# Two blocks at the head of each MLP section multiplied as residual and branch apart

**Profile.** How to read it: one execution, slowest core, us unless ns; L and a number is a source line. 1 busy time by engine, 2 the same in 40 slices (tenths; PEclk the granted TensorE clock), 3 DMA queues, 4 the chain that set the end, 5 groups by cost and what they waited for, 6 DMA issues and landing times.

```text
span 3040.1 us, 47054 instructions
## 1 busy us (share of the span) xinstructions
PE 3016.0 (99%) x17482; PEld 2643.5 (87%) x17482; DVE 2167.3 (71%) x2878; ACT 1464.6 (48%) x1834; POOL 289.7 (10%) x191
## 2 busy tenths in 40 slices
PE   8999999999999999999999999999999999999999
PEld 7888888888888888888888888888888888888888
DVE  6776765767666686776856666676789865889764
ACT  5334544434334565555533334344666645666544
POOL 0003300000000410004100000002300004200003
PEclk9999999999999999999999999999999999999999
DMA  6555455555555544445455555555444445444435
GB/s 259 190 179 194 166 187 187 193 186 187 193 184 189 180 170 177 171 175 181 173 187 193 186 187 179 197 190 194 168 165 166 158 147 185 175 167 152 163 145 191
DMA packets 77430, 548.44 MB, mean 180 GB/s; under 512 B 8576, under 2 KB 9088, under 8 KB 11520
## 3 DMA queue, kind: packets, MB, share of 16 engines
q1 hardware_dynamic: 77312, 546.81, 49.9%
HBM read 544.68 MB, written 2.10 MB: 180 GB/s over the span
## 4 chain that ended last, share of the span: by engine, by line
PE 46%; DVE 4%; issue 1%; ACT 1%; DMA 0%; DVEq 0%; POOL 0%; SPq 0%
PE acc L314 26%; PE acc L321 14%; DVE w_low L1350 1%; PE acc L827 1%; PE score L534 1%; PE acc L352 1%; PE acc L834 1%; PE acc L362 0%; DVE y L1366 0%; PE head_out L563 0%; PE acc L391 0%; ACT swapped L1035 0%; PE acc L380 0%; PE score L542 0%; DVE prob L1550 0%
## 5 line engine op out<-in xcount | busy, mean ns | idle before, releaser
L910 ACT ACTIVATE w_high<-raw 128x2048 fp32r<-128x2048 f32 x511 | 975.6, 1910 | 1099.1 <-DMA raw<-stream 1098.4
L1350 DVE TENSOR_TENSOR w_low<-raw,w_high 128x2048 fp32r<-128x2048 f32 (+1 forms) x509 | 1163.4, 2286 | 137.1 <-ACT w_high L910 134.1
L314 PE MATMUL acc<-xs,w_high 128*128 128x512 f32 x4444 | 1095.5, 394 | 0.8 <-ACT w_high L910 0.6
L314 PEld LDWEIGHTS acc<-xs,w_high 128*128 128x128 f32 x4444 | 815.0, 189 | 167.2 <-issue 7.6
L314 PE MATMUL acc<-inner,w_high 128*128 128x512 f32 x2880 | 692.8, 391 | 0.0
L314 PEld LDWEIGHTS acc<-inner,w_high 128*128 128x128 f32 x2880 | 527.9, 188 | 101.6 <-issue 0.7
L321 PEld LDWEIGHTS acc<-xs,w_low 128*128 128x128 f32 x4450 | 578.1, 191 | 21.3
L321 PE MATMUL acc<-xs,w_low 128*128 128x256 f32 x4450 | 593.0, 283 | 0.0
L1366 DVE TENSOR_REDUCE y<-acc 128x256 f32<-128x512 f32 x374 | 258.1, 690 | 415.9 <-PE acc L321 410.4
L321 PEld LDWEIGHTS acc<-inner,w_low 128*128 128x128 f32 x2976 | 382.2, 191 | 15.1
L321 PE MATMUL acc<-inner,w_low 128*128 128x256 f32 x2976 | 386.7, 282 | 0.0
(11 more groups left out here) (197 smaller groups left out, 1621.2 us busy)
## 6 DMA issues: line engine op xcount, KB each, us to landing
raw<-stream SPq DMA_DIRECT2D x514, 1024.0 KB, 4.8
out<-finished SPq DMA_DIRECT2D x8, 256.0 KB, 2.0
h<-x_t SPq DMA_DIRECT2D x3, 512.0 KB, 10.6
consts<-tables SPq DMA_DIRECT2D x1, 960.0 KB, 16.7
h<-x_t SPq DMA_DIRECT2D x2, 256.0 KB, 4.3
raw<-stream SPq DMA_DIRECT2D x2, 256.0 KB, 4.7
raw<-stream SPq DMA_DIRECT2D x1, 512.0 KB, 7.0
branch<-w_spatial SPq DMA_DIRECT2D x1, 512.0 KB, 17.5
```

What stands on the lines that cost most here:

```text
L314: nc.tensor.matmul(acc[s if bank is None else bank][:, :], w_high[:, s, kt * P:(kt + 1) * P], x[:, kt, :, :], start=(kt == first_of[0]), s ...
L910: nc.scalar.activation(w_high[:, s, 0:units * P], raw[:, s, 0:units * P], ACT.Copy)\
L1350: V.tensor_tensor(w_low[:, s, 0:units * P], raw[:, s, 0:units * P], w_high[:, s, 0:units * P], ALU.subtract).then_inc(low_ready, 1)
```

**Timings so far.**

- Median of 3 runs: 3042.98 us
- Profiled execution: 3041.83 us, span 3040.1 us
- TensorE (PE) busy: 3016.0 us, 99% of the span
- VectorE (DVE) busy: 2167.3 us, 71%
- ScalarE (ACT) busy: 1464.6 us, 48%
- GpSimd (POOL) busy: 289.7 us, 10%
- Granted TensorE clock, mean: 0.998 of full speed

**Reference program.**

```python
def rmsnorm(x, g):
    y = x * rsqrt(mean(x * x, axis=-1) + 1e-6)
    return y * g

h = h + rmsnorm(mix, norm_mix_post[layer])              # mix: the sublayer before
f = square(relu(rmsnorm(h, norm_mlp_pre[layer]) @ w_up[layer])) @ w_down[layer]
h = h + rmsnorm(f, norm_mlp_post[layer])
```

**Change tried.** The blocks 0 and 1 of the MLP sections' first three chunks are multiplied before the norm is known: the old `h` straight into the chunk's bank (`residual`), the branch into three halves of the `score` banks (`added`). VectorE multiplies the latter by the post-norm's scale, which is kept as a row in `scale_pre` (`scale_part`), and adds them to the chunks' bank sums (`add_part`). The norm updates the blocks in the order 2 to 15, then 0 and 1. The fourth chunk runs in that order and takes the statistics in between; the spread of the new root moves into the fifth chunk. The preparation of the four input parts (`parts_high`, `parts_low`) is that of the attention sections. Conversions of the next weights are placed anew on ScalarE and VectorE.

```diff
-            def product_first(c, n):
...
+            def three_first(c, n, r, k):
+                pe.wait_ge(high_ready, c + 3)
+                pe.wait_ge(low_ready, c + 3)
+                pe.wait_ge(summed, c - 1)
+                pe.wait_ge(sem("part_ready"), 2 * PARTED * (k + 1))
+                def residual(a):
+                    first_of[0] = 0
+                    for s in range(3):
+                        high_unit(s, a, xs)
+                        low_unit(s, a, xs, False)
+                def added(a, chunks):
+                    for s in chunks:
+                        to = score[s // 2][:, s % 2 * TOKENS:(s % 2 + 1) * TOKENS]
+                        for i, (part, w) in enumerate(((0, w_high), (0, w_low), (1, w_high))):
+                            mm = nc.tensor.matmul(to, w[:, s, a * P:(a + 1) * P], xs[:, KB - PARTED + a, part, :],
+                                                  start=(a == 0 and i == 0 and s % 2 == 0),
+                                                  stop=(a == PARTED - 1 and i == 2), skip_group_check=True)
+                    return mm
+                residual(0)
+                added(0, (0,))
+                last_square(n - 1)
+                added(0, (1, 2))
+                residual(1)
+                spread(r)
+                added(1, (0, 1, 2)).then_inc(sem("parts_done"), 1)
+                first_of[0] = None
+                come = KB * n - PARTED
+                pe.wait_ge(sem("xs_high"), come + PARTED + 1)
...
+                for kt in range(PARTED + 1, KB):
+                    pe.wait_ge(sem("xs_ready"), come + kt + 1)
+                    for s in range(3):
+                        high_unit(s, kt, xs)
+                        mm = low_unit(s, kt, xs, kt == KB - 1)
...
-                        product_first(c, n)
-                        product(c + 3, 3, xs, hooks={STAT_AT: lambda: stat_pre(n, n), SPREAD_AT: lambda: spread(r)})
-                    with pe.Fori(int(first), KB // 4) as i:
+                        three_first(c, n, r - 1, k)
+                        product(c + 3, 3, xs, order=list(range(PARTED, KB)) + list(range(PARTED)),
+                                hooks={0: updated, 1: lambda: stat_pre(n, n)})
+                        for s in range(4):
+                            product(c + 4 + s, s, xs, hooks={SPREAD_AT: lambda: spread(r)} if s == 0 else None)
+                    with pe.Fori(2 * int(first), KB // 4) as i:
...
-                for i, (b, width) in enumerate(NORM_GROUPS if k is None else PARTED_GROUPS):
+                for i, (b, width) in enumerate(PARTED_GROUPS):
...
+                        if not attention:
+                            dve.wait_ge(summed, c - 1)
+                            V.tensor_copy(unused, acc[3][:, 0:TB]).then_inc(summed, 1)
+                            V.tensor_copy(scale_pre[:, :], extra[:, 0:TOKENS]).then_inc(sem("post_row_kept"), 1)
                         low(c + 3, 3)
...
+            def scale_part(s, k):
+                half = score[s // 2][:, s % 2 * TOKENS:(s % 2 + 1) * TOKENS]
+                dve.wait_ge(sem("parts_done"), k + 1)
+                dve.wait_ge(sem("post_row_kept"), k // 2 + 1)
+                V.tensor_tensor(half, half, scale_pre[:, :], ALU.mult).then_inc(sem("part_scaled"), 1)
+            def add_part(c, s, k):
...
+                V.tensor_tensor(y[:, s % 2, :], y[:, s % 2, :], half, ALU.add).then_inc(sem("part_added"), 1)
-            def norm_scale(r, sd, copied):
+            def three_sums(c, r, sd, copied, k):
                 mean(r, D, NORM_EPS, "stat_done", sd + 1)
+                for s in range(2):
+                    sum_halves(c + s, s)
+                    scale_part(s, k)
+                    add_part(c, s, k)
+                ahead(c + 1, 1)
+                scale_part(2, k)
+                ahead(c + 2, 2)
+                dve.wait_ge(sem("part_scaled"), 3 * (k // 2) + 3)
                 scale_out(r, copied, scale_pre[:, :])
```

More of the change, by code:

```diff
@@ L80 @@
 MASKED = -1e30
-NORM_GROUPS = [(0, 1), (1, 1)] + [(b, 2) for b in range(2, KB, 2)]
-STAT_AT, SPREAD_AT = 0, 6
+SPREAD_AT = 8
 PARTED = 2
+ATTENTION = (1, 3, 4)
 PARTED_GROUPS = [(2, 1), (3, 1)] + [(b, 2) for b in range(4, KB, 2)] + [(0, 2)]
@@ L476, in last_square @@
                 column_sums(sq[:, 1, :], False, True).then_inc(sem("square_added"), 1)
-            def stat_post(m, r):
-                last_square(m)
-                spread(r)
             def parted(c, n, a, k, n_token, bank):
@@ L519, in wide_first @@
                 wide_product(c + 3, 3, 3, xs, bank, xs_base=KB * n - PARTED)
+            def three_first(c, n, r, k):
[27 more added lines that the diff above has]
+                for s in range(3):
+                    nc.tensor.matmul(acc[s][:, 0:TOKENS], w_high[:, s, PARTED * P:(PARTED + 1) * P], xs[:, PARTED, 0, :],
+                                     start=False, stop=False, skip_group_check=True)
+                    low_unit(s, PARTED, xs, False)
+                pe.wait_ge(sem("xs_ready"), come + PARTED + 1)
+                for s in range(3):
+                    nc.tensor.matmul(acc[s][:, TOKENS:], w_high[:, s, PARTED * P:(PARTED + 1) * P], xs[:, PARTED, 1, :],
+                                     start=False, stop=False, skip_group_check=True)
+                for kt in range(PARTED + 1, KB):
+                    pe.wait_ge(sem("xs_ready"), come + kt + 1)
+                    for s in range(3):
+                        high_unit(s, kt, xs)
+                        mm = low_unit(s, kt, xs, kt == KB - 1)
+                        if kt == KB - 1:
+                            mm.then_inc(product_done, 1)
@@ L581, in out_section, with mlp_section, updated @@
                 last_products(c0 + KB - 4, m)
-            def mlp_section(c0, split0, n, r, m):
+            def mlp_section(c0, split0, n, r, m, k):
+                def updated():
+                    pe.wait_ge(sem("xs_ready"), KB * (n + 1))
                 def quarter(q, first, last):
@@ L650, in _ @@
             out_section(C_OUT0, 0, 2, 0, order=[b for j in range(A_BLOCKS) for b in (A_BLOCKS + j, j)])
-            stat_post(0, 1)
-            mlp_section(C_MLP0, 16, 1, 2, 1)
+            mlp_section(C_MLP0, 16, 1, 2, 1, 0)
             def dilated_scores(hd):
@@ L666, in _ @@
                 if i == 0:
-                    wide_first(c, 2, 4, 2 - off, 0, 0)
+                    wide_first(c, 2, 4, 2 - off, ATTENTION[0], 0)
                 else:
@@ L698, in _ @@
                 36: lambda: turn_prob(hd, hd % 2), 41: lambda: dilated_weigh(hd)})
-            stat_post(2, 5)
-            mlp_section(C_MLP1, 96, 3, 6, 3)
+            mlp_section(C_MLP1, 96, 3, 6, 3, 2)
             for l in range(LAYERS):
@@ L724, in diff_weigh @@
                     weigh(u0 + 2 * hd, 0, v_four[:, :, hd * P:(hd + 1) * P], o0 + hd, four=HEADS // 4 + l, count=2)
-                wide_first(c0, 4 + l, r0, 0, 1 + l, u0)
+                wide_first(c0, 4 + l, r0, 0, ATTENTION[1 + l], u0)
                 for hd in range(DA_HEADS):
@@ L924, in input_high, with norm_input @@
                                      scale=column(G_PRE + KB * n + b)).then_inc(sem("xs_high"), 1)
-            def norm_input(n, c, k=None):
-                order = list(range(KB)) if k is None else list(range(PARTED, KB)) + list(range(PARTED))
+            def norm_input(n, c, k):
+                order = list(range(PARTED, KB)) + list(range(PARTED))
                 for i, b in enumerate(order):
-                    if k is not None and b == KB - KT_WIDE:
+                    if b == KB - KT_WIDE:
                         high(c + 3, 3)
-                    if k is not None and b == 0:
+                    if k in ATTENTION and b == 0:
                         high(c + 4, 0)
                     act.wait_ge(sem("h_ready"), KB * (n - 1) + i + 1)
-                    if k is not None and b == KB - PARTED:
+                    if b == KB - PARTED:
                         act.wait_ge(sem("parts_done"), k + 1)
@@ L939, in norm_input @@
                     square(h[:, b, :], squares_pre(n) + i, i, lambda: None)
-                if k is None:
-                    high(c + 3, 3)
             def parts_high(n):
@@ L991, in up_four @@
                             c = c0 + 2 * KB * q + j
-                            if not (first_four and s == 0):
+                            if first_four and s % 2 == 0:
+                                ahead(c + 1, s + 1)
+                                if s == 0:
+                                    ahead(c + 2, s + 2)
+                            if not first_four:
                                 ahead(c, s)
@@ L1110, in _ @@
                 gating(j, False)
-            out_section(C_OUT0, 0)
-            norm_input(1, C_MLP0)
+            out_section(C_OUT0, 0, parts=1)
+            norm_input(1, C_MLP0, 0)
             def tables_and_lambdas():
@@ L1120, in _ @@
             mlp_section(C_MLP0, 16, 1, tables_and_lambdas)
```

(58 more changed lines are left out.)

**After the run.** The edit hardly moved the run time (+0.26%).

The changed kernel takes 3050.18 us (median of 11 runs, 3048.11 to 3052.33) against 3042.71 us before (11 runs): a ratio of 1.0026, 95% interval 1.0018 to 1.0034. It is slower by 7.5 us.

What follows compares the result with a forecast made beforehand. TensorE was taken to bound the whole kernel, busy 3016.0 of 3040.1 us. Gap filling against added matmuls and a fourth-chunk stall netted 1.3 us slower in each of two sections, 2.5 in all: 3045.5 us, range 3039 to 3050.

Steps and rivals of the forecast that it cites:

- the spread would end 2.7 us later than before: First MLP section's head: with added products and the square's column sum ahead, the spread ends near 333.3 instead of 330.6.
- the three chunks would end at the same time: First MLP section: 14 blocks take 14.9 us and waits about 1.3, so the three chunks end near 351, as before.
- the second section to be like the first: Second MLP section: the first section's loss was taken for each of two sections, 1.3 us slower, 2.5 in all.
- the stall in the fourth chunk: Fourth chunk: last squares added near 356.6, its other blocks ending near 354.5, a stall of some 2 us.
- the fourth chunk's end: First MLP section: the fourth chunk ends near 359, where it ended near 357.2 before.
- a wait before the fifth chunk that may go: Fifth chunk: a wait of about 0.3 us for its high part may go.
- 1.3 us a section: Net forecast for the MLP sections: 1.3 us slower in each of two, 2.5 in all.
- the chance given to a loss of over 0.2%: Whole kernel: slower 0.13, beside within 0.2% 0.80 and faster 0.07.
- The way named for the other side: Start not held up, statistics early: 4.4 us gap and slow products less 2.1 us, some 4 us a section, 3035 us.
- The price of the added work: TensorE in each MLP section: 18 more half-width matmuls cost about 2.1 us; no chance of its own given.

Runs made afterwards that it cites:

- companion: The kernel before, timed beside an experiment's kernel on one chip: 3041.93 us beside the first four experiments, 3043.25 us beside the fifth.

**Why the prediction was wrong.**

The main cause: the change fills TensorE's gap with work that stands in front of the very statistics that end the gap, and this work in its turn waits for the low part of a third weight chunk. The norm's column sum and spread queue behind it, so the norm's first step came 5.16 us (first MLP section) and 8.18 us (second) behind the sublayer's last output chunk, where it had come 2.86 us behind it. That is 2.30 + 5.32 = 7.6 us in the profiled execution; between the medians the kernel lost 7.5 us. With the column sum put ahead of all products and the spread behind the first residual block, and every added matmul kept, the kernel took 3044.44 us instead of 3050.18.

The traces part the two halves of this cause. With the changed order, the norm's first step came 4.5 us behind the third chunk's low part wherever the granted clock stayed at 1.00 (4.51, 4.52 and 4.53 in three section starts, the part being ready 0.65 to 2.22 us behind the output chunk). With the statistics ahead it came 1.93 to 2.05 us behind that part in five starts at full clock. So the order costs some 2.5 us a section, 5 us in all, and 5.0 us came back by each kernel's own companion. The part's time comes on top, microsecond for microsecond, and so does a fall of the granted clock: 6.08 us instead of 4.5 in the changed kernel's second section.

Why the head start paid nothing against it: from the norm's first step on, TensorE had two blocks less of the first three weight chunks to multiply. At the end of these chunks in the first section it was 2.3 us ahead by that count (352.94 - 334.76 = 18.18 us, against 351.09 - 330.63 = 20.46). But the fourth chunk stalled for the blocks updated last and for their squares (1.20 and 0.18 us), and the eighth chunk waited 0.59 us for ScalarE's high part of its weights. That conversion stood behind activations, which stood behind VectorE's sums, scalings and weight conversions. So the eighth chunk came 44.02 us behind the norm's first step, where it had been 44.18. In the second section the head start went another way: the granted clock fell behind the fourth chunk's stall of 1.15 us (0.79 over 1470 to 1475 us, 0.87 over 1475 to 1480), and the fourth and fifth chunk lost 2.8 us where those of the first section lost 1.4. Filling the fourth chunk's stall alone, by multiplying its late blocks last, moved the wait to the fifth and eighth chunk (0.48 and 1.13 us) and gained nothing, 3051.75 us. With the statistics ahead, the late blocks last and that conversion made earlier, the eighth chunk came 42.7 us behind the norm, and the kernel took 3040.57 us, a ratio of 0.9993 (0.9984 to 1.0002) to the kernel before.

Point by point:

- The prediction said that the spread would end 2.7 us later than before and that the three chunks would end at the same time. For the first section this was right: the norm began 2.30 us later, and the three chunks ended level within 0.05 us.
- It took the second section to be like the first, with the first product at 1.1 us behind the output chunk and every product at the full clock. This is the step that failed by most. There the third chunk's low part was ready 2.1 us behind the last output chunk (1442.05 against 1439.95), since its high part had waited 1.59 us for the load. TensorE stood idle for 1.86 us, and its next products ran at the lower of its two clocks (1.2 GHz): 0.64 us from pair to pair, where 0.35 is usual, with a mean granted clock of 0.72 over 1440 to 1445 us. The norm began 5.32 us late. The prediction had seen that the first product waits for this part, but took the part's time from one place in one execution. In 14 section starts of seven kernels the load behind it took 5.76 to 7.33 us from issue to landing, and the part was ready 0.65 to 2.22 us behind the output chunk. The change makes the statistics wait for it.
- It put the stall in the fourth chunk at some 2 us, and the fourth chunk's end at 1.8 us later than before. In the first section that was near: the trace shows waits of 1.38 us, and the section is 1.0 us late at the start of the fifth chunk and 1.4 us at that of the sixth.
- It credited some 0.3 us for a wait before the fifth chunk that may go. It did go (0.28 us before, none after), but a wait before the eighth chunk made the first section 0.86 us later still. VectorE's and ScalarE's queue behind the norm was not in the sum at all.
- Net, 1.3 us a section were forecast (its own terms, 1.8 less 0.3, give 1.5); 2.25 and 5.32 were lost in the profiled execution. The time lies 0.2 us above the range, and the chance given to a loss of over 0.2% was 0.13.
- The way named for the other side, statistics that come early and a start that is not held up, does exist, but was worth less than the 4 us a section named: it needed three reorderings, gave 0.88 and 0.86 us in the two sections of the profiled execution, and the ratio's interval then still holds 1.

The price of the added work was the strongest rival. It isn't the cause of the whole: with nearly all of it left out the kernel still took 3046.62 us, 4.7 above the kernel before, and with all of it kept and the order mended it was not slower than before. A share of some 3 us (2.8 by the medians against each kernel's companion, 4 by the ratios, 1.0026 less 1.0013) goes with it, in part because nine of the 18 matmuls stood ahead of the spread; the two can't be parted from these runs. Letting the start go ahead without the third low part was not tried, so what a start without that wait would gain isn't shown by a run.

The Trainium skill's page "Perfetto Trace Analysis", section "Optimization Strategy", advises to look for the gaps of the engine in question and to make the dependencies that end them start sooner or complete faster. The runs here agree: what filled the gap cost 7.5 us, and what started the dependency sooner took the kernel from 3050.18 to 3044.44 us.

**What to carry to other kernels.**

Work put into a gap must not stand ahead of the small instructions on which the end of the gap depends, where the engine takes both in order: issue those first, and fill behind them. Then measure from the event that ends the gap to a fixed later point. If that stretch has the same length with and without the head start, look for what took the gain in it. In one section here it was a wait for another engine's queue, and the gain came only when that queue was shortened too; in the other it was a lower clock behind a stall, and the equal length was a coincidence. A start that waits for one more buffer than before also inherits the jitter of the load behind it, so every place where the pattern occurs should be looked at.

**What the runs showed of the hardware.**

A short wait on TensorE can cost more than its length: behind the 1.86 us in the changed kernel's second section the granted clock fell from its full 2.4 GHz to 1.2 GHz, and the residual block's three pairs took 2.03 us (1442.15 to 1444.18) instead of some 1.05. In the first section, behind 0.42 us, it did not fall. The length of the wait alone does not decide it: at the same place in the kernel with the fourth chunk's late blocks last, TensorE waited 1.98 us and the clock stayed at 1.00 (1440 to 1445 us); with the statistics ahead, the late blocks last and the conversion earlier it stayed so behind 0.99 us, and without the last of these it fell behind 0.98 (0.72 over 328 to 333 us). Inside the changed kernel's fourth chunk it stayed at 1.00 behind 1.20 us in the first section and fell behind 1.15 us in the second. The Trainium skill's page "TensorE: Matmul & The Clock Gate", section "HAM oscillation — how this bites in real kernels", describes a kernel whose matmuls wait for data longer than they run, so that each burst starts at the lower clock. The second section's trace shows such a start behind a single wait, with 0.72 granted over 1440 to 1445 us; the waits of 1.98 and 0.99 us show that it does not follow each time. The kernel before, which was idle for 4.4 us there but for a few small matmuls, had its slow stretches too (0.66 granted over 333 to 338 us, 0.50 over 1440 to 1445). With the statistics alone put ahead of the products the clock stayed at 1.00 through both heads (325 to 335 and 1432 to 1442 us), but fell in the second section's fourth chunk behind a stall of 1.10 us (0.71 over 1462 to 1467 us).
